# First attention's output projection in three single-pass products of split operands, on one Trainium2 core

## What was changed

Each projection product becomes three matmuls of fp32r operands: hi x hi, hi x lo, lo x hi. During the q and k products of the attention ScalarE casts the projection's weights into `wo_hi` (slots 5 and 6, where the first weights are dead), four casts of 128 x 2048, and GpSimd subtracts in place, so that the low parts stand in slots 0 and 1. For each head GpSimd copies the eviction `oT` into `oT_hi` and subtracts in place to `oT_lo`. Since slots 5 and 6 are now in use until the projection's end, the dense layer's units 0 and 1 keep their high parts in dead columns of the arena (`head_hi`) and their low parts in place of their weights, units 2 and 3 wait for the projection's end, and the slot of the dense layer's first piece (`fg0`) is refilled after its products instead of after its split. The remaining heads of the first row tile go head by head over both column halves. VectorE's subtraction for unit 1 comes after two additions and a scaling of rows. The arena's tiles are laid out in another order.

```diff
--- before.py
+++ after.py
@@ -194,6 +194,10 @@
         self.pT_ready = sem("pT_ready")
         self.pv_mm = sem("pv_mm")
         self.oT_ready = sem("oT_ready")
+        self.oT_hi_ready = sem("oT_hi_ready")
+        self.oT_lo_ready = sem("oT_lo_ready")
+        self.wo_hi_ready = sem("wo_hi_ready")
+        self.wo_lo_ready = sem("wo_lo_ready")
         self.wo_mm = sem("wo_mm")
         self.h_attn0 = sem("h_attn0")
 
@@ -334,17 +338,18 @@
             return v.rearrange(pattern, **dims) if pattern else v
 
 
+        qT = carve(MH * S, "p (k n) -> p k n", k=MH)
+        probs = carve(MH * 3 * P, "p (k n) -> p k n", k=MH)
+        pT = carve(2 * 3 * P, "p (k n) -> p k n", k=2)
+        qrT = carve(4 * S, "p (k n) -> p k n", k=4)
+        krT = carve(S)
+        MLA_DEAD = used[0]
         cq = carve(TT * QL, "p (t n) -> p t n", t=TT)
         ckv = carve(TT * KVL, "p (t n) -> p t n", t=TT)
         cqT = carve(3 * S, "p (k n) -> p k n", k=3)
         ckvT = carve(2 * S, "p (k n) -> p k n", k=2)
-        qT = carve(MH * S, "p (k n) -> p k n", k=MH)
         qr = carve(TT * MH * ROPE, "p (t n) -> p t n", t=TT)
-        qrT = carve(4 * S, "p (k n) -> p k n", k=4)
-        krT = carve(S)
         kr = carve(TT * P, "p (t n) -> p t n", t=TT)
-        probs = carve(MH * 3 * P, "p (k n) -> p k n", k=MH)
-        pT = carve(2 * 3 * P, "p (k n) -> p k n", k=2)
         cosn = carve(TT * 2 * HALF, "p (t n) -> p t n", t=TT)
         ang = carve(6 * TT * HALF, "p (a t n) -> p a t n", a=6, t=TT)
         rtmp = carve(2 * MH * HALF, "p (a n) -> p a n", a=2)
@@ -353,6 +358,11 @@
         kT = xn[:].rearrange("p t n -> p (t n)").rearrange("p (k n) -> p k n", k=MH)
         v_rows = xT[:].rearrange("p k n -> p (k n)").rearrange("p (t n) -> p t n", t=TT)
         oT = xT2
+        oT_hi = over("oT_hi", [P, KD, S], "arena", 0)
+        oT_lo = over("oT_lo", [P, KD, S], "xT2", 0)
+        wo_hi = over("wo_hi", [P, 2, KD, 512], "ring", 5 * SLOT)
+        lo_slot = [over("lo_slot%d" % n, [P, SLOT], "ring", n * SLOT) for n in range(5)]
+        head_hi = over("head_hi", [P, 2, SLOT // 2], "arena", MLA_DEAD)
 
 
         used[0] = 2 * 6 * S
@@ -367,6 +377,7 @@
         fhh = carve(2 * FC, "p (a n) -> p a n", a=2)
         fsg = carve(2 * FC, "p (a n) -> p a n", a=2)
         BIAS0 = used[0]
+        assert BIAS0 + AH * P == MLA_DEAD
         bias0 = carve(AH * P, "p (k n) -> p k n", k=AH)
         bias1 = carve(AH * S, "p (k n) -> p k n", k=AH)
         onehot = sb("onehot", [P, 2, 3, P], BF16)
@@ -492,7 +503,8 @@
             name, n, last = "f%s%d" % (kind, c), f_cols(c), units_of(kind, c)[-1]
             if kind == "d":
                 return (name, fd[:, 4 * c:4 * c + n // P, :], n // P, D, s.wlo_ready, last + 1)
-            return (name, (fg if kind == "g" else fu)[:, :, c * FC:c * FC + n], KD, n, s.wlo_ready, last + 1)
+            sem, count = (s.fgu_mm, 2) if name == "fg0" else (s.wlo_ready, last + 1)
+            return (name, (fg if kind == "g" else fu)[:, :, c * FC:c * FC + n], KD, n, sem, count)
 
         for c in range(FCH):
             stream += [ffn_piece("g", c), ffn_piece("u", c)]
@@ -530,6 +542,9 @@
             kind, c, k0, nk, cols = units[q]
             w = w_of("f%s%d" % (kind, c))
             w = w[:, :, k0 * cols:(k0 + 1) * cols] if kind == "d" else w[:, k0:k0 + nk, :]
+            if q < 2:
+                lo = lo_slot[slot_of[where["fg0"]]][:, q * nk * cols:(q + 1) * nk * cols]
+                return [w] + [v.rearrange("p (k n) -> p k n", k=nk) for v in (head_hi[:, q, :], lo)]
             return [w] + [v[:, q % 2, 0:nk * cols].rearrange("p (k n) -> p k n", k=nk) for v in (w_hi, w_lo)]
 
 
@@ -740,6 +755,17 @@
                 c = slice(AH * kk, AH * kk + AH)
                 pool.dma_start(tabs_h[32 * kk:32 * kk + 32, 0, c], rel_bias).then_inc(s.rel_loaded, 16)
                 pool.dma_start(tabs_h[32 * kk + 1:32 * kk + 32, 1, c], rel_bias[0:31, :]).then_inc(s.rel_loaded, 16)
+            for half in range(2):
+                for k in (0, 4):
+                    w = w_of("wo%d" % half)[:, k:k + 4, :]
+                    lo = lo_slot[slot_of[where["wo%d" % half]]][:, k * 512:(k + 4) * 512].rearrange("p (k n) -> p k n", k=4)
+                    pool.wait_ge(s.wo_hi_ready, 2 * half + k // 4 + 1)
+                    nc.gpsimd.tensor_tensor(lo, w, wo_hi[:, half, k:k + 4, :].bitcast(F32), ALU.subtract).then_inc(s.wo_lo_ready, 1)
+            for i in range(MH):
+                pool.wait_ge(s.oT_ready, i + 1)
+                nc.gpsimd.tensor_copy(oT_hi[:, i, :], oT[:, i, :]).then_inc(s.oT_hi_ready, 1)
+                pool.wait_ge(s.oT_hi_ready, i + 1)
+                nc.gpsimd.tensor_tensor(oT_lo[:, i, :], oT[:, i, :], oT_hi[:, i, :].bitcast(F32), ALU.subtract).then_inc(s.oT_lo_ready, 1)
             for n in range(2):
                 for t in range(TT):
                     rstd_of_halves(n, t)
@@ -836,6 +862,12 @@
                 act.wait_ge(s.qk_mm, u + 1)
                 dst = qT if u < 4 else kT
                 act.copy(dst[:, 2 * (u % 4):2 * (u % 4) + 2, :], ps[:, QK_BANK[u], :].rearrange("p (k n) -> p k n", k=2)).then_inc(s.qk_ready, 1)
+                if 3 <= u < 7:
+                    half, k = divmod(4 * (u - 3), KD)
+                    if k == 0:
+                        weights_here(act, "wo%d" % half)
+                        act.wait_ge(*((s.latq_mm, 2) if half == 0 else (s.latkv_mm, 2)))
+                    act.copy(wo_hi[:, half, k:k + 4, :], w_of("wo%d" % half)[:, k:k + 4, :]).then_inc(s.wo_hi_ready, 1)
             for n in range(4):
                 t, half = n // 2, n % 2
                 act.wait_ge(s.ukv_v_mm, n + 1)
@@ -858,7 +890,9 @@
             def w_hi_part(q):
                 w, hi, _ = unit_of_weights(q)
                 weights_here(act, "f%s%d" % units[q][:2])
-                if q >= 2:
+                if 2 <= q < 4:
+                    act.wait_ge(s.wo_mm, 4)
+                elif q >= 4:
                     act.wait_ge(*used_up(q - 2))
                 act.copy(hi, w).then_inc(s.whi_ready, 1)
 
@@ -1162,9 +1196,13 @@
             pe.wait_ge(s.qrT_ready, 4)
             def wo_product(t, half, heads):
 
-                w = w_of("wo%d" % half)
+                out, c = ps[:, 2 * t + half, :], slice(t * P, (t + 1) * P)
+                lo = lo_slot[slot_of[where["wo%d" % half]]][:].rearrange("p (k n) -> p k n", k=KD)
                 for k in heads:
-                    mm = pe.matmul(ps[:, 2 * t + half, :], oT[:, k, t * P:(t + 1) * P], w[:, k, :], start=(k == 0), stop=(k == KD - 1))
+                    pe.wait_ge(s.oT_lo_ready, k + 1)
+                    pe.matmul(out, oT_hi[:, k, c], wo_hi[:, half, k, :], start=(k == 0), stop=False)
+                    pe.matmul(out, oT_hi[:, k, c], lo[:, k, :], start=False, stop=False)
+                    mm = pe.matmul(out, oT_lo[:, k, c], wo_hi[:, half, k, :], start=False, stop=(k == KD - 1))
                 if k == KD - 1:
                     mm.then_inc(s.wo_mm, 1)
 
@@ -1180,15 +1218,13 @@
                     scores(i + 4)
                 if i >= FILL0:
                     if i == FILL0:
-                        weights_here(pe, "wo0")
-                        weights_here(pe, "wo1")
+                        pe.wait_ge(s.wo_lo_ready, 4)
                         pe.wait_ge(s.s_ready, 6)
-                    pe.wait_ge(s.oT_ready, i - FILL0 + 1)
                     wo_product(0, 0, (i - FILL0,))
                     wo_product(0, 1, (i - FILL0,))
-            pe.wait_ge(s.oT_ready, MH)
-            wo_product(0, 0, range(MH + 1 - FILL0, KD))
-            wo_product(0, 1, range(MH + 1 - FILL0, KD))
+            for k in range(MH + 1 - FILL0, KD):
+                wo_product(0, 0, (k,))
+                wo_product(0, 1, (k,))
             wo_product(1, 0, range(KD))
             rows_to_T(1, 0, 4)
             wo_product(1, 1, range(KD))
@@ -1781,7 +1817,9 @@
                 w, hi, lo = unit_of_weights(q)
                 weights_here(dve, "f%s%d" % units[q][:2])
                 dve.wait_ge(s.whi_ready, q + 1)
-                if q >= 2:
+                if 2 <= q < 4:
+                    dve.wait_ge(s.wo_mm, 4)
+                elif q >= 4:
                     dve.wait_ge(*used_up(q - 2))
                 dve.tensor_tensor(lo, w, hi.bitcast(F32), ALU.subtract).then_inc(s.wlo_ready, 1)
 
@@ -1799,11 +1837,11 @@
                     dve.tensor_tensor(xT_lo[part], x_gained(t, b), xT_hi[part].bitcast(F32), ALU.subtract).then_inc(s.xT_ready, 1)
 
             w_lo_part(0)
-            w_lo_part(1)
 
             add_out(0, s.wo_mm, s.h_attn0)
             add_out(1, s.wo_mm, s.h_attn0)
             scale_lower(0)
+            w_lo_part(1)
             add_out(2, s.wo_mm, s.h_attn0)
             evac_xT_split(0)
             add_out(3, s.wo_mm, s.h_attn0)
```

## The program it belongs to

```python
def mla(xn, positions, w_in, g_q, g_kv, w_uq, w_ukv, w_o):
    ...
    def block(args):
        ...
        p = jax.nn.softmax(s, axis=-1).astype(v.dtype)
        return jnp.einsum('bhqk,bkhd->bqhd', p, v)
    o = lax.map(block, (to_blocks(q_nope), to_blocks(q_rope), jnp.arange(nb)))
    o = jnp.moveaxis(o, 0, 1).reshape(B, S, MLA_HEADS * V_HEAD)
    return o @ w_o          # (256 x 1024) @ (1024 x 1024)

def reference(...):
    ...
    h = h + mla(xn, ...)
    xn = rmsnorm(h, g_ffn[l])
    h = h + swiglu(xn, ffn_w_gate[j], ffn_w_up[j], ffn_w_down[j])
```

## The kernel as it stood

| what | value |
|---|---|
| time, median of 3 runs | 1233.49 us (1233.23 to 1233.8) |
| the profiled execution's own time | 1232.91 us |
| its span in the trace | 1231.1 us |
| TensorE (PE) matmuls busy | 1170.7 us, 95% |
| VectorE (DVE) busy | 329.1 us, 27% |
| ScalarE (ACT) busy | 206.1 us, 17% |
| GpSimd (POOL) busy | 37.1 us, 3% |
| chain that ended last | PE 80%, DMA 11%, DVE 4%, issue 3%, ACT 2% |
| granted TensorE clock, mean | 0.991 |

### Its profile

How to read it: one execution, slowest core, us unless ns; L and a number is a source line. 1 busy time by engine, 2 the same in 40 slices (tenths; PEclk the granted TensorE clock), 3 DMA queues, 4 the chain that set the end, 5 groups by cost and what they waited for, 6 DMA issues and landing times.

```text
span 1231.1 us, 21722 instructions
## 1 busy us (share of the span) xinstructions
PE 1170.7 (95%) x9429; PEld 579.1 (47%) x9430; DVE 329.1 (27%) x723; ACT 206.1 (17%) x395; POOL 37.1 (3%) x55
## 2 busy tenths in 40 slices
PE   7999999999999999898999989999999989998997
PEld 4765777778765533223333423333343333334333
DVE  3364766667363302102002010110201101020112
ACT  2252433333263100000010000001010010101001
POOL 2100000000200030000000000000000000000000
PEclk9999999999999999999999999999999999999999
DMA  9613554336624889999999999999999999999994
GB/s 341 235 69 129 215 204 145 129 119 238 252 118 182 346 333 425 427 428 425 427 426 425 425 425 425 426 426 426 425 425 424 424 426 427 425 425 403 410 426 199
DMA packets 56035, 413.30 MB, mean 336 GB/s; under 512 B 4702, under 2 KB 10076, under 8 KB 32140
## 3 DMA queue, kind: packets, MB, share of 16 engines
q1 hardware_dynamic: 54464, 410.40, 81.5%
q0 software_dynamic: 944, 1.29, 0.3%
q10 hardware_dynamic: 540, 0.29, 0.1%
HBM read 410.91 MB, written 1.05 MB: 335 GB/s over the span
## 4 chain that ended last, share of the span: by engine, by line
PE 80%; DMA 11%; DVE 4%; issue 3%; ACT 2%; ACTq 0%; POOL 0%; DVEq 0%; SPq 0%; POOLq 0%
PE ps L1517 35%; DMA ring<-in_moe_w_gate 7%; PE ps L1493 6%; DMA ring<-in_moe_w_down 4%; PE ps L1205 4%; PE ps L1201 4%; PE ps L1559 4%; PE ps L1202 4%; PE ps L1497 3%; PE ps L1535 3%; PE ps L1377 2%; PE ps L1167 2%; PE ps L1484 2%; PE ps L1328 2%; PE ps L1066 2%
## 5 line engine op out<-in xcount | busy, mean ns | idle before, releaser
L1517 PE MATMUL ps<-ring,arena 128*32 128x448 f32 x4864 | 472.5, 547 | 22.9 <-issue 13.5
L1517 PEld LDWEIGHTS ps<-ring,arena 128*32 128x32 f32 x4864 | 159.6, 111 | 329.0 <-issue 320.2
L1559 PE MATMUL ps<-ring,arena 128*64 128x512 f32 x280 | 124.0, 595 | 12.9 <-DMA ring<-in_moe_w_down 8.9
L1560 PE MATMUL ps<-ring,arena 128*64 128x512 f32 x280 | 124.0, 595 | 0.0
L2040 DVE TENSOR_TENSOR arena<-arena,ps 128x448 f32<-128x448 f32 x38 | 22.3, 605 | 288.7 <-PE ps L1517 288.3
L1786 DVE TENSOR_TENSOR w_lo<-ring,w_hi 128x2048 fp32r<-128x2048 f32 x33 | 75.5, 2292 | 59.9 <-ACT w_hi L863 58.6
L1493 PE MATMUL ps<-ring,arena 128*32 128x512 f32 x504 | 87.1, 593 | 2.3 <-DVE arena L2045 2.3
L1494 PE MATMUL ps<-ring,arena 128*32 128x512 f32 x168 | 85.9, 593 | 0.0
L863 ACT CAST w_hi<-ring 128x2048 fp32r<-128x2048 f32 x33 | 62.9, 1908 | 114.1 <-PE ps L1205 114.1
L1559 PEld LDWEIGHTS ps<-ring,arena 128*64 128x64 f32 x280 | 36.9, 137 | 94.1 <-issue 66.5
L2022 DVE TENSOR_TENSOR h<-h,ps 128x512 f32<-128x512 f32 x36 | 24.8, 688 | 182.6 <-PE ps L1535 182.6
(11 more groups left out here) (289 smaller groups left out, 1083.2 us busy)
## 6 DMA issues: line engine op xcount, KB each, us to landing
ring<-in_moe_w_gate SPq DMA_DIRECT2D x64, 1792.0 KB, 21.0
ring<-in_moe_w_up SPq DMA_DIRECT2D x61, 1792.0 KB, 21.2
ring<-in_moe_w_down SPq DMA_DIRECT2D x56, 1792.0 KB, 23.4
ring<-in_moe_w_down SPq DMA_DIRECT2D x16, 896.0 KB, 24.0
ring<-in_ffn_w_gate SPq DMA_DIRECT2D x5, 2048.0 KB, 7.8
ring<-in_ffn_w_up SPq DMA_DIRECT2D x5, 2048.0 KB, 7.9
ring<-in_ffn_w_down SPq DMA_DIRECT2D x5, 2048.0 KB, 7.7
ring<-in_mla_w_o SPq DMA_DIRECT2D x2, 2048.0 KB, 25.5
```

The lines of the kernel that those rows point to most:

```text
L1517: mm = pe.matmul(ps[Q * q:Q * q + Q, bank_of(a, j), 0:CH], lhs, piece(m)[:, c0:c0 + CH], start=first, stop=last)
L1559: pe.matmul(ps[0:NARROW, DOWN_BANK, :], lhs, w[:, 0:512], start=first, stop=last)
L1560: mm = pe.matmul(ps[64:64 + NARROW, DOWN_BANK + 1, :], lhs, w[:, 512:1024], start=first, stop=last)
```

## A guess before measuring

It took TensorE's matmuls to bound the output projection; the 32 products save 5.4 us, less 0.3 for new handovers, with added work beside the chain, giving 1228.4 us against 1233.49 before, range 1227.0 to 1231.0.

## Timing with the edit

The edit cost 0.52% of the run time.

The change made the kernel slower: 1238.41 us, median of 5 runs (1238.33 to 1242.11), against 1233.49 us; ratio 1.0052, 95% interval 1.0040 to 1.0063. The profiled execution took 1238.37 us, its span is 1236.5 us, 5.4 us more than before.

A forecast was written before the change was run, and what follows sets the result against it.

The forecast's parts named there:

- The finish time: Projection weights: GpSimd's four subtractions run from 48 to 67 us, ahead of TensorE's first fill at 79 us.
- The other side it named: Attention, 65 to 79 us: GpSimd slows VectorE, late halves cost eight heads about 1 us each; 8 us loss, 1236 us; slower 0.03.
- The gain itself: Output projection: a product falls from 0.86 to 0.69 us, 32 products from 27.5 to 22.1 us, 5.4 us less.
- The casts on ScalarE: Beside the chain: four casts of 1.9 us between evictions; lag under 4 us, made up before the value products are evicted.
- the first row tile's norm beside the products: Projection: the norm needs some 3.5 us behind its two additions, and the next products cover 5.5 us.
- the last head's splits: Projection: one head's GpSimd copy and subtraction take about 1 us; TensorE has 4 us of other heads' products ahead.
- GpSimd's four subtractions: Projection weights: four 2048-column subtractions take about 19 us, judged from a 1024-column add of 2.35 us.
- the later stages: After the projection: they follow in order on the same chain and should shift with its gain of nearly 5.4 us.

## Review

### Why the prediction was wrong

**Main cause.** The kernel got slower (1238.4 us against 1233.5) because GpSimd's four long subtractions of the projection's weights held up VectorE while TensorE waited for VectorE. Three of VectorE's instructions for the rotary embedding (rope) of q, those with both inputs in SBUF, took 3.7 us instead of 0.42, each until a GpSimd subtraction of 4.6 us ended. TensorE idled 7.2 us, came back at the lower level of its clock (0.50 of the full one), which cost 2.2 us more, and the attention's first scores began 9.6 us late. That outweighs the 5.5 us that the three-pass products save; 2.1 us more were lost at the entry of the experts' loop. The kernel before with nothing but these four GpSimd instructions added took 1242.2 us, 9.3 us more. With the subtractions made by VectorE in its own idle time the changed kernel took 1230.2 us, 3.2 us less than the kernel before beside it (interval 1.6 to 3.9).

**The step that failed.** The prediction checked when GpSimd's subtractions would be done (67 us) against when TensorE first needs them (79 us), and so counted them as work beside the chain that costs nothing. The finish time was right: they ran from 48.2 to 66.7 us. What was left out is what they do to VectorE while they run, in a stretch where the rope was done at 52.4 us and TensorE wanted it at 55.1 us, 2.7 us to spare against three waits of 3.3 us. The term missing from its sum is this wait, 7.2 us of idle TensorE and 2.2 us of clock. An engine's work is free only if what it shares is free as well.

**The rule behind it.** The Trainium skill, page "SBUF — State Buffer", section "SBUF: two separate sides", states that VectorE and GpSimd share a port pair under an exclusive lock: a VectorE instruction with two SBUF inputs and a GpSimd instruction that reads SBUF do not share its bandwidth, the later one blocks until the other is done. This trace agrees: 3.7 us for the instructions with two SBUF inputs, 0.42 us for their neighbours with one input in PSUM. By that rule the loss could have been foreseen from the trace of the kernel before: three such instructions start there at 49.20, 50.58 and 51.95 us, behind GpSimd's forecast start at 48, at up to 4.6 us each. In one point the runs go beyond one instruction's length: with pieces of 0.75 us the rope's instructions waited 0.2 us, but VectorE's 2-column scaling waited 3.7 us, past several pieces.

**The other side it named.** The prediction did name GpSimd slowing VectorE, but in the softmax from 65 us on and through late halves of the heads, 1 us for each of eight heads. In the changed kernel neither happened: the attention's steps kept their pace (16.6 us from the first scores to the first product of the projection, as before), and no product waited for GpSimd's small splits. The blow fell earlier, in the rope, and the price came from the long instructions, not from the small ones. That the 1236 us it gave for this case lie near the measured 1238.4 is luck. Only with the subtractions moved behind the rope, or cut into short pieces, did the softmax wait, once, for 3.6 and 3.7 us.

**What was right.** The gain itself. A product of three passes takes 0.69 us instead of 0.86, and from the first scores to the projection's last addition the changed kernel saved 5.5 us (5.4 foreseen). The casts on ScalarE, the first row tile's norm beside the products, and the last head's splits cost nothing on the chain. GpSimd's four subtractions took 18.5 us, 19 foreseen.

**A second error, of size.** The prediction let the later stages shift by what the projection gains; at one place this was off by 2.1 us. TensorE idles 2.33 us instead of 0.26 at the entry of the experts' loop. The change puts 64 more TensorE instructions ahead of that loop, and the kernel before with 64 more at its start shows 2.27 us there; with 256 more (in the changed kernel with VectorE's subtractions) it is 0.27 us. A mere shift in time doesn't do it: the kernel before with GpSimd's four instructions added reached the loop 10.3 us late and idled 0.29 us. So it hangs on where the loop lies in the program, whose instructions arrive by DMA in pieces of about 16 KB. In 14 us around the entry two pieces arrive in the slow placement and one in the fast. That TensorE waits for the second piece is argued from this; no trace shows the wait by name. The Trainium skill, "Runtime: NRT & Kernel Launch", section "Instruction fetch mechanics", has the refill in 16 KiB blocks of 256 instructions and calls the cost of crossing a boundary mostly hidden. If the wait is for such a block, it is not hidden at this loop entry, where the idle time is 2 us. In four of the five profiled executions with this placement the clock falls behind it too, and the loop's first 96 products take 10.5 to 10.9 us instead of 9.2.

**Moving the work is not enough.** Started after the rope, or cut into 32 pieces, GpSimd's subtractions still cost: the first softmax scaling took 3.7 and 3.9 us instead of 0.17, and TensorE idled and lost its clock. That took 6 us in each, which eats the gain of 5.5 us; with the idle time and the clock at the loop's entry both kernels stayed 4 us above the kernel before. Neither of the two places tried for 18 us of GpSimd work is free, while VectorE has 7.9 us idle ahead of the attention and does a subtraction in 2.3 us instead of 4.6.

### What to carry to other kernels

Before giving work to GpSimd, list VectorE's instructions in the same stretch that have both inputs in SBUF or scale from SBUF into SBUF (reductions on SBUF alone kept their 0.29 us here), and take the length of one GpSimd instruction for each as the price, or more where GpSimd's instructions follow each other without a pause; where TensorE waits for one of them, add what its clock costs after the idling. Compare that with VectorE doing the work in its own idle time. A change of a few dozen TensorE instructions ahead of a loop can move the time by 2 to 3 us by itself; measure that apart, by padding the program before with instructions that delay nothing, so that it isn't taken for the change's effect.

### What the runs showed of the hardware that was not expected

- Cutting GpSimd's instruction into 32 pieces of 0.75 us without a pause between them did not let VectorE's 2-column scaling in: it took 3.92 us instead of 0.17 and ended with the last piece. Two-input instructions among the same pieces took 0.61 us instead of 0.42.
- Reductions that read and write SBUF alone kept their 0.29 us beside a GpSimd subtraction for which a scaling of 2 columns took 3.73 us instead of 0.17.
- 64 TensorE instructions more ahead of a loop, without any change in the loop, made the idle time at its entry 2.27 us instead of 0.26, and 256 more gave 0.27 us. Behind the same idle time the clock fell in four profiled executions of five.
- A semaphore increment on TensorE took about 0.15 us: 192 of them delayed its first work from 8.6 to 30.2 us.
